# A sample's late keys on GpSimd and query rows copied to SBUF, in a hybrid decoder step

**Profiler page.** How to read it: one execution, slowest core, us unless ns; L and a number is a source line. 1 busy time by engine, 2 the same in 40 slices (tenths; PEclk the granted TensorE clock), 3 DMA queues, 4 the chain that set the end, 5 groups by cost and what they waited for, 6 DMA issues and landing times.

```text
span 1411.8 us, 16539 instructions
## 1 busy us (share of the span) xinstructions
PE 1259.9 (89%) x6415; PEld 528.3 (37%) x6415; DVE 482.0 (34%) x1019; ACT 234.3 (17%) x460; POOL 68.1 (5%) x69
## 2 busy tenths in 40 slices
PE   6997988988897899999999999999999999999996
PEld 4453333356644433333333333333333333333332
DVE  2267988432326412312132121321213212132124
ACT  1234443211411110110110100111011010011102
POOL 2010000005007000000000000000000000000000
PEclk9998988899997999999999999999999999999998
DMA  9989898998999999999999999999999999999993
GB/s 356 342 307 391 342 394 320 366 385 303 344 365 370 346 417 427 427 428 427 428 429 428 428 430 428 427 430 429 428 428 429 428 428 429 428 428 430 428 427 158
DMA packets 51740, 557.14 MB, mean 395 GB/s; under 512 B 7021, under 2 KB 9301, under 8 KB 15885
## 3 DMA queue, kind: packets, MB, share of 16 engines
q1 hardware_dynamic: 50629, 553.04, 96.0%
q0 software_dynamic: 1072, 3.57, 0.6%
HBM read 552.02 MB, written 71.72 MB: 442 GB/s over the span
## 4 chain that ended last, share of the span: by engine, by line
DMA 50%; PE 38%; DVE 8%; issue 1%; ACT 1%; SPq 1%; DVEq 0%; ACTq 0%
DMA wide<-in_w_gate_up 49%; PE bank L1895 12%; PE bank L1587 3%; PE bank L1608 2%; PE bank L1924 2%; PE bank L1690 2%; PE bank L1630 2%; PE bank L1440 2%; DMA wide<-in_cache_k_win 1%; PE bank L1520 1%; DVE small L1132 1%; PE bank L1436 1%; PE bank L1678 1%; DVE wide L1129 1%; PE bank L1877 1%
## 5 line engine op out<-in xcount | busy, mean ns | idle before, releaser
L1895 PE MATMUL bank<-wide,att 128*64 128x512 f32 x2048 | 463.3, 596 | 58.6 <-DMA wide<-in_w_gate_up 58.4
L1895 PEld LDWEIGHTS bank<-wide,att 128*64 128x64 f32 x2048 | 139.3, 136 | 362.6 <-issue 228.6
L1924 PE MATMUL bank<-slim,att 128*64 128x512 f32 x1024 | 226.8, 595 | 0.0
L1372 DVE TENSOR_SCALAR att<-bank 128x512 f32<-128x512 f32 x32 | 22.1, 692 | 469.1 <-PE bank L1895 469.1
L1924 PEld LDWEIGHTS bank<-slim,att 128*64 128x64 f32 x1024 | 70.6, 137 | 152.2 <-issue 149.2
L1351 DVE TENSOR_TENSOR x<-x,bank 128x512 f32<-128x512 f32 x68 | 46.6, 686 | 233.0 <-PE bank L1877 226.4
L954 ACT ACTIVATE att<-att 128x512 f32<-128x512 f32 x32 | 20.2, 630 | 517.4 <-DVE att L1372 517.4
L1877 PE MATMUL bank<-tb,att 128*128 128x512 f32 (+1 forms) x192 | 84.7, 611 | 1.8 <-issue 1.3
L963 ACT ACTIVATE tb<-bank 64x512 f32<-64x512 f32 x64 | 37.9, 592 | 234.1 <-PE bank L1924 233.7
L1608 PE MATMUL bank<-slim,ta 128*128 128x512 f32 x128 | 59.7, 621 | 3.0 <-DVE wide L1130 3.0
L1132 DVE TENSOR_REDUCE small<-wide 128x24 f32<-128x1536 f32 x28 | 49.1, 1753 | 1.0
(11 more groups left out here) (279 smaller groups left out, 1153.4 us busy)
## 6 DMA issues: line engine op xcount, KB each, us to landing
wide<-in_w_gate_up SPq DMA_DIRECT2D x128, 2048.0 KB, 25.5
slim<-in_w_down SPq DMA_DIRECT2D x64, 2048.0 KB, 22.0
out_k_win_sample<-in_cache_k_win SPq DMA_DIRECT2D x16, 2044.0 KB, 19.4
out_v_win_sample<-in_cache_v_win SPq DMA_DIRECT2D x16, 2044.0 KB, 27.8
wide<-in_w_in SPq DMA_DIRECT2D x8, 1024.0 KB, 14.2
wide<-in_cache_v_win SPq DMA_DIRECT2D x8, 1024.0 KB, 4.9
wide<-in_cache_mem_k SPq DMA_DIRECT2D x8, 1024.0 KB, 23.5
wide<-in_cache_mem_v SPq DMA_DIRECT2D x8, 1024.0 KB, 13.0
```

The source lines that it names most:

```text
L1895: ins = M(bk[half[h], :], rows[:, k, :], wide[:, k, c:c + 512], start=False, stop=k == KC - 1)
L1924: ins = M(bank_y[half[h], :], aT[:, f % 4, f // 4, :], slim[:, f, 512 * h:512 * h + 512], start=f == 0, stop=f == KC - 1)
```

**Old kernel.**

| | before |
|---|---|
| time, median of 3 | 1412.86 us |
| the profiled execution's own time | 1413.55 us |
| its span | 1411.8 us |
| TensorE busy | 1259.9 us (89%) |
| VectorE busy | 482.0 us (34%) |
| ScalarE busy | 234.3 us (17%) |
| GpSimd busy | 68.1 us (5%) |
| mean granted TensorE clock | 0.962 |
| chain that ended last | DMA 50%, PE 38%, DVE 8% |

**Reference program.**

```python
def _dilated_branch_sample(q, k_all, v_all, window, dil, rel_bias):
    T = q.shape[1]
    n_hist = k_all.shape[1] - T
    steps = window // dil
    s = jnp.arange(steps + 1)
    idx = (n_hist + jnp.arange(T))[:, None] - s[None, :] * dil
    ...
    kg = k_all[:, idx_c]
    vg = v_all[:, idx_c]
    bias = rel_bias[_t5_bucket(s * dil)].T.astype(jnp.float32)
    logits = jnp.einsum('bthd,btjhd->bhtj', q, kg, preferred_element_type=jnp.float32) + bias[None, :, None, :]
    logits = jnp.where(valid[None, None], logits, NEG)
    ...
# DILATED = ((128, 1), (512, 4), (2048, 16)); the three branches are merged by their softmax denominators
```

**Patch.** ScalarE copies each query row from its bank into one of two SBUF buffers (`qsb`). GpSimd multiplies slot 8 with it, adds the halves of each head (64 to 32 to 16 elements) and leaves 16 partial products a head in `part`; VectorE multiplies and reduces only the two other slots, and once a sample reduces `part` for all four queries. GpSimd's sum over partitions for sample b - 1 is now issued between the second and third row of sample b.

```diff
--- before.py
+++ after.py
@@ -191,6 +191,8 @@
 
         own = hn[:, 2, 0:AW + DEC_T]
         kept = wf[:, 15360:15872]
+        qsb = att[:, 6912:7936].rearrange("p (s n) -> p s n", n=AW)
+        part = att[:, 0:512].rearrange("p (t h n) -> p t h n", t=DEC_T, h=HEADS)
         qrows = slimf[0:96, 0:512]
         qparts = hn[0:96, 2, 516:772].bitcast(bf16)
         rowsel = hn[0:96, 2, 772:788].bitcast(bf16)
@@ -411,6 +413,11 @@
         parts_in = sem("parts_in")
         qrows_in = sem("qrows_in")
         qparts_in = sem("qparts_in")
+        row_used = sem("row_used")
+        late_prod = sem("late_prod")
+        late_summed = sem("late_summed")
+        late_half = sem("late_half")
+        late_scored = sem("late_scored")
         toph = sem("toph")
         hots = sem("hots")
         gexp = sem("gexp")
@@ -652,7 +659,30 @@
             read_out(pool, "uts")
             pool.dma_start(o["pool_sample"][0, :, STATE - DEC_T:STATE, :], pool_rows[:, 512:1024]).then_inc(stored["pool"], 16)
 
+            def late_row(b, t):
+
+                n = DEC_T * b + t
+                kw, pd = (kwin[b % 2], prod) if b else (kfirst, prod_first)
+                read_out(pool, "qb", b, t)
+                if n:
+                    pool.wait_ge(late_scored, n)
+                nc.gpsimd.tensor_tensor(pd[:, 2, :], kw[:, 8, :], qsb[:, t % 2, :], ALU.mult).then_inc(late_prod, 1)
+                pool.wait_ge(late_prod, n + 1)
+                full = pd[:, 2, :].rearrange("p (h d) -> p h d", d=HD)
+                nc.gpsimd.tensor_tensor(full[:, :, 0:32], full[:, :, 0:32], full[:, :, 32:64], ALU.add).then_inc(late_half, 1)
+                pool.wait_ge(late_half, n + 1)
+                nc.gpsimd.tensor_tensor(part[:, t, :, :], full[:, :, 0:16], full[:, :, 16:32], ALU.add).then_inc(late_scored, 1)
+
+            def sum_all(b):
+                pool.wait_ge(zpart, b + 1)
+                nc.gpsimd.partition_all_reduce(zz, zs, P, bass.bass_isa.ReduceOp.add).then_inc(zall, 1)
+
             for b in range(DEC_B):
+                pool.wait_ge(late_k, b + 1)
+                late_row(b, 0), late_row(b, 1)
+                if b:
+                    sum_all(b - 1)
+                late_row(b, 2), late_row(b, 3)
                 pool.wait_ge(scored, b + 1)
                 nc.gpsimd.partition_all_reduce(gm, mx, P, bass.bass_isa.ReduceOp.max).then_inc(gmax, 1)
                 if b == 0:
@@ -661,8 +691,6 @@
                         pool.dma_start(o[kp][0, 0].rearrange("(t p) h d -> p t (h d)", p=P), qkvn[:, c, 0:2, :]).then_inc(stored["kv"], 16)
                         pool.dma_start(o[ks][0, :, KEEP:PAST].rearrange("b t h d -> b t (h d)"),
                                        qkvn[0:NS, c, 2, :]).then_inc(stored["kv"], 16)
-                pool.wait_ge(zpart, b + 1)
-                nc.gpsimd.partition_all_reduce(zz, zs, P, bass.bass_isa.ReduceOp.add).then_inc(zall, 1)
                 if b in (3, 4):
                     if b == 3:
                         for t in range(2):
@@ -670,6 +698,7 @@
                                 read_out(pool, "mk", t, h)
                         pool.dma_start(o["mem_k_prompt"][0, 0].rearrange("(p t) h d -> p t (h d)", p=P),
                                        hn[:, 0:2, :]).then_inc(stored["mk"], 16)
+            sum_all(DEC_B - 1)
             for t in range(2):
                 for h in range(2):
                     read_out(pool, "mv", t, h)
@@ -772,6 +801,14 @@
                 act.wait_ge(v_in, 64 * (b + 1))
                 late_rows(vwin, late_v)
 
+            def row_copy(b, t):
+                n = DEC_T * b + t
+                if n >= 2:
+                    act.wait_ge(late_prod, n - 1)
+                    act.wait_ge(row_used, n - 1)
+                ps, s = product(act, "qb", b, t)
+                A(qsb[:, t % 2, :], ps[:, :], ACT.Copy).then_inc(s, 1)
+
             def turned_in(t):
                 t0, n = TOK[t]
                 for name, dst in (("trq", qT), ("trk", kT)):
@@ -798,6 +835,8 @@
             act.wait_ge(loaded["mem"], 16)
             for t in range(2):
                 root(3 + t, P, hn[:, t, :], mkTf[:, 0:D] if t == 0 else mkTf[:, D:2 * D])
+            for t in range(DEC_T):
+                row_copy(0, t)
             rows_out(1)
             turned_in(1)
 
@@ -844,10 +883,12 @@
 
             unit_exp(0)
             late_keys(1)
+            row_copy(1, 0), row_copy(1, 1)
             for lot in range(2):
                 for f in FILL[0, lot]:
                     fill(f)
             for b in range(1, DEC_B):
+                row_copy(b, 2)
                 unit_pt(b - 1)
                 if b >= 2:
                     sample_out(b - 2)
@@ -855,10 +896,12 @@
                 late_values(b - 1)
                 for f in FILL[b, 0]:
                     fill(f)
+                row_copy(b, 3)
                 unit_out(b - 1)
                 unit_exp(b)
                 if b + 1 < DEC_B:
                     late_keys(b + 1)
+                    row_copy(b + 1, 0), row_copy(b + 1, 1)
                 for f in FILL[b, 1]:
                     fill(f)
             unit_pt(DEC_B - 1)
@@ -1124,16 +1167,20 @@
             def row(b, t):
 
                 kw, pd = (kwin[b % 2], prod) if b else (kfirst, prod_first)
-                ps, s = product(dve, "qb", b, t)
+                n = DEC_T * b + t
                 pair = kw[:, 0:8, :].rearrange("p (k s) n -> p k s n", k=2)[:, :, t, :]
-                V.tensor_tensor(pd[:, 0:2, :], pair, ps[:, :].unsqueeze(1).broadcast_to([P, 2, AW]), ALU.mult)
-                V.tensor_tensor(pd[:, 2, :], kw[:, 8, :], ps[:, :], ALU.mult).then_inc(s, 1)
                 read_out(dve, "qb", b, t)
-                link(V.tensor_reduce(S_[b % 2][:, :, t, :], pd.rearrange("p k (h d) -> p k h d", d=HD), AX.X, ALU.add))
+                V.tensor_tensor(pd[:, 0:2, :], pair, qsb[:, t % 2, :].unsqueeze(1).broadcast_to([P, 2, AW]), ALU.mult).then_inc(row_used, 1)
+                dve.wait_ge(row_used, n + 1)
+                link(V.tensor_reduce(S_[b % 2][:, 0:2, t, :], pd[:, 0:2, :].rearrange("p k (h d) -> p k h d", d=HD), AX.X, ALU.add))
 
             def largest_score(b):
                 s = S_[b % 2]
-                link(V.tensor_tensor(s, s, bsw[:, :, :, :], ALU.add))
+                dve.wait_ge(late_scored, DEC_T * b + DEC_T)
+                V.tensor_reduce(s[:, 2, :, :], part[:, :, :, :], AX.X, ALU.add).then_inc(late_summed, 1)
+                link(V.tensor_tensor(s[:, 0:2], s[:, 0:2], bsw[:, 0:2, :, :], ALU.add))
+                dve.wait_ge(late_summed, b + 1)
+                link(V.tensor_tensor(s[:, 2], s[:, 2], bsw[:, 2, :, :], ALU.add))
                 link(V.tensor_reduce(mx, s.rearrange("p k t h -> p (t h) k"), AX.X, ALU.max))
                 V.tensor_tensor(mx[0:NS, :], mx[0:NS, :], bfr[:, b, :, :].rearrange("p t h -> p (t h)"), ALU.max).then_inc(scored, 1)
 
@@ -1142,7 +1189,6 @@
                 dst = bfr[:, :, :, :].rearrange("p b t (c h) -> p h c (b t)", h=2)[:, h]
                 V.tensor_tensor(dst, dst, ps[0:NS, 0:128].rearrange("p (c q) -> p c q", q=NS), ALU.add).then_inc(s, 1)
             dve.wait_ge(k_in[0], 64)
-            dve.wait_ge(late_k, 1)
             for t in range(DEC_T):
                 row(0, t)
             for h in range(2):
@@ -1159,7 +1205,6 @@
                 dve.wait_ge(expd, 2 * b)
                 share(b - 1, b, P * (UNITS[b - 1][1] + 1))
                 dve.wait_ge(k_in[b % 2], 64 * (b // 2 + 1))
-                dve.wait_ge(late_k, b + 1)
                 for t in range(DEC_T):
                     row(b, t)
                     if t < 3:
```

**After the run.** Change in run time: +11.4%.

The kernel after takes 1572.77 us (median of 4 runs, 1571.91 to 1573.67) against 1413.2 us before (median of 4): 1.1138 times as long, 95% interval 1.1125 to 1.1152, or 160 us more.

What follows compares the result with a forecast made beforehand. A 20.0 us loop paces the sample units: net 0.6 us in four or five turns, 1 to 2 last, about 1 around the fourth, up to 1 from first scores: 5 us, 4.5 reaching the end; 1408.4 us, range 1403.5 to 1414.

Steps and rivals of the forecast that it cites:

- GpSimd gets an estimated 2.0 us a row: Sample units: GpSimd's operations of 512, 256 and 128 elements per row, estimated at 1.1, 0.6 and 0.3 us.
- The range's upper end, 1414 us: Slowest time in the predicted range for the whole kernel, 1403.5 to 1414 us.
- the strongest way to a slower kernel: GpSimd operations hold up VectorE fully at row and division: 1.4 us lost over seven turns, 1421 us; slower 0.13.
- The loop and what bounds it: Sample units, 105 to 255 us: sum, one row, division, value products, fill, transposes, exponent; 20.0 us a turn.
- The gain of a row, about 1.1 us: VectorE's row in the loop loses the 0.61 us product and shortens its reduction from 1.76 to 1.2 us.
- The net of the change: Whole kernel: 5 us gained in the sample units, of which 4.5 us reach the end.
- Contention: Sample units: VectorE products with both operands in SBUF wait for GpSimd's operations; 0.5 us a turn taken for it.

**Why the prediction was wrong.**

**The main cause.** The change makes GpSimd alternate between two-operand operations and the reduction over partitions, four times a sample, and each change of kind leaves it idle for 6 to 12 us in a loop that took 20 us. A sample took 43.9 us, 31.4 of them such steps; the rest was GpSimd's own operations but for 0.9 us, so its order of operations had become the loop. With the reductions replaced by copies, and all else of the change kept, the kernel took 1407.7 us instead of 1572.8, and the kernel before with the same replacement 1412.1; with a single-column two-operand operation of 0.18 us put ahead of each reduction of the kernel before, that took 1511.6 instead of 1413.2; with a copy in its place 1409.6; with GpSimd's operations regrouped so that the changes of kind are halved, the kernel after took 1508.4. What GpSimd does in a step stays open: that it is a load of code is not seen in any row, and the two queues of kind "instruction" moved the same 26 and 13 packets in the kernel before and in it with 31 more steps. The Trainium skill, GPSIMD Engine Reference, section "Instruction dispatch", says that the first call to a freshly loaded kernel pays a load of about 6 us that has no visible instruction in a profile. The trace agrees in length for the steps to a reduction while the DMA engines are idle (5.90 us at a DMA share of 0.00); but in the sample units of the changed kernel the step came back at every change of kind, 29 times, and not at a first call alone, and to a two-operand operation it was longer, 6.9 us and more in the kernel after.

**The step that failed: "GpSimd gets an estimated 2.0 us a row".** The operations themselves were sized well enough: 1.25 + 0.72 + 0.46 = 2.4 us a row. What the term lacked was the way from one kind to the other. The row was there to be read, in the waits of GpSimd of the kernel before, where its first two-operand operation after the last reduction (L682, at 336 us) stands with nothing that released it:

```profile
POOL att L682 <- issue: 8.2, 1, 8.2
```

8.2 us of "issue", once in that kernel and off the chain. With the reductions replaced by copies the same operation followed the one ahead of it after 0.1 us. The sum of durations took GpSimd's rows from a stretch without reductions, and asked nothing of the order into which they were put. The range's upper end, 1414 us, left the case out, and the strongest way to a slower kernel was sought in contention, at 1421 us. (Its own terms, 1.4 us in each of seven turns on top of 1412.86, add up to 1422.7; nothing hangs on the difference.)

**The loop and what bounds it: right once the steps are gone.** The prediction had the pace set by sum, one row, division, value products, fill and exponent, 20.0 us a turn, with one of four rows in it. Without the reductions the changed kernel ran this loop, at 19.3 us in the turn read. With them GpSimd's order was the loop, at 43.9 us, and VectorE's row was off the chain in the sample read.

**The gain of a row, about 1.1 us: right.** VectorE's row took 2.37 us instead of 3.50 in the kernel without the reductions. The net of the change, forecast as 4.5 us, was 4.4 us between medians once the steps were gone, but 3.2 between means, and the last sum of exponents started 3.3 us earlier; that the medians came so near the forecast is partly luck. The parts are not each measured. One turn of that kernel took 21.8 us: TensorE stood idle for 5.3 us ahead of the value products, 2.7 in the turn behind it, because ScalarE had waited 3.7 us for a window of values from the cache.

**Contention: real and small, as forecast.** The prediction put 0.5 us a turn for it. In one turn of the kernel without reductions (223.1 to 242.5 us), the row's product ran undisturbed (1.14 us) and the division's product took 0.57 instead of 0.30 us, so it was about 0.3 us there. Without the reductions, a product of VectorE with both operands in SBUF took 1.21 us where it was alone and up to 2.28 us beside a product of GpSimd. The Trainium skill, SBUF — State Buffer, section "SBUF: two separate sides", has GpSimd and such VectorE operations exclude each other for a whole operation; the trace agrees (2.28 us, ending 1.1 us after a GpSimd operation that had begun 0.5 us ahead of it). It was not the cause of the loss: with all of it kept and the steps gone, the kernel was faster than before.

**What stays behind as the stage slows.** The granted clock of TensorE over 110 to 425 us was 0.67 on average, between its two levels of 2.4 GHz (1.00) and 1.2 GHz (0.50), after stretches in which it stood idle (149.9 of 315 us busy); in the kernel before it was 0.86 over its sample units, 101 to 255 us. A fill of 16 matmuls took 9.08 us in one sample, at a granted clock of 0.78, against 7.13 us at 1.00. That did not lengthen the sample of 43.9 us, which GpSimd fills by itself, with no piece of TensorE on the chain. It is a consequence and not a cause: without the reductions the clock was 0.83 from 200 to 220 us, the same as in the kernel before.

**What to carry to other kernels.**

Before work moves to GpSimd, write down the order of its operations after the change, and count how often it goes between two-operand operations and the reduction over partitions; each such step was 6 to 12 us here, and the four of a sample (31 us) took three times as long as the work moved to GpSimd in it (10.6 us over four rows). If both kinds are needed, group them, or keep one on another engine. In a profile the step is idle time of GpSimd ended by "issue"; one such row in the kernel before is enough of a warning, wherever it stands.

**What the runs showed of the hardware.**

- The step to a reduction took 5.8 to 6.9 us in most cases and 7.7 to 11.1 us in others, that to a two-operand operation 6.8 to 11.9 us, once 15.0 us. A copy right after a reduction needs none, nor does a reduction after a copy.
- The step does not wait for the operands of the operation behind it. In the kernel after GpSimd's last product of one sample ended at 235.85 us, VectorE had the maxima ready at 237.51, and the reduction began at 241.80: 5.95 us after the product, but 4.3 after its operands. So the step can be hidden where GpSimd comes early. In the kernel before with one extra operation ahead of each reduction, the first pair shows it: GpSimd waited 25.0 us between the two, and the reduction began 0.1 us after VectorE had its operands ready at 100.73 us.

```profile
75.19 0.64 POOL L658 TENSOR_TENSOR small<-ones 128x1 f32<-128x1 f32 x1 [0.36 <-issue]
...
100.86 0.46 POOL L660 PARTITION_ALL_REDUCE small<-small  x1 [25.04 <-DVE small L1142]
```

- Long steps mostly fell together with busy DMA engines. Two stretches of the kernel after (busy time of the engines, granted clock, DMA share, GB/s), a step to a product and a step to the sum:

```profile
198.40:210.20 11.80, 4.10 (x17) 3.41 (x17) 3.39 (x5) 0.00 (x0) 0.02 (x1) 0.50 1.00 386
216.40:222.20 5.80, 0.21 (x1) 0.00 (x0) 0.11 (x1) 0.70 (x3) 0.00 (x0) 0.50 0.00 0
```

and two of the kernel before with one extra operation, both steps to a reduction, 9.5 and 5.8 us:

```profile
166.90:176.40 9.50, 6.36 (x19) 2.94 (x17) 2.54 (x3) 0.98 (x2) 0.01 (x1) 1.00 0.97 389
188.60:194.40 5.80, 0.00 (x0) 0.00 (x0) 0.00 (x0) 0.00 (x0) 0.05 (x1) 0.50 0.00 0
```

  But with GpSimd's operations regrouped a step to a product took only 7.6 us at a DMA share of 0.78, and no run changed the traffic alone, so that the traffic makes the step longer is argued, not shown.
